# Small products between the memory chunks' large ones, and output projections as plain fp32 products, in a hybrid decoder layer on 8 cores

## The chip, the cores and the metric

The kernel runs on the 8 cores of one Trainium2 chip. Each core works alone on its share of the tokens; no data passes between cores. The metric is the device time of the slowest core in microseconds. The kernel before took 355.83 us (median of 3 runs, 355.77 to 356.71).

## The reference

One layer of a decoder with two branches. The prompt has 1024 positions of width 1024, the sample group 8 sequences of 4 positions.

```
h = x + W_out [ window attention with sinks(n1) ; gated group norm of retention(n1) ],  n1 = RMSNorm(x)
h = h + cross attention(RMSNorm(h), memK, memV)     4 heads of 256, 256 memory tokens
h = h + W_down relu(RMSNorm(h) W_up)^2              hidden width 4096
y = RMSNorm(h)
memK = RMSNorm(mem) W_xk,  memV = RMSNorm(mem) W_xv
```

All data and weights are fp32. Window attention has 8 heads of 64 over 128 positions, retention has 4 heads (64 for queries and keys, 128 for values) with a decaying state. Outputs are y, the windows' keys and values, the retention states, and memK and memV.

## The kernel before

**Tokens.** Each core takes 128 prompt positions and one sample sequence of 4 positions, so T = 132 columns. Activations lie transposed: 128 partitions by 8 blocks of the width by T columns.

**Weights.** All weights come in chunks of 1 MB ("kv", "q0", ..., 8 blocks by 256 output columns), in the order of `CHUNKS` (L46): the input projection, memory keys mk0 to mk3, memory values mv0 to mv2, out0 to out3, xq0 to xq3, mv3, xo0 to xo3, up0 to up15, and 16 chunks of the down projection. `slot` (L61) gives each chunk a place in SBUF: a ring of four buffers, and eight from the MLP on. SyncE issues the loads in the order of the list; `chunk` (L360) first waits until the chunk that held the place before has been used.

**Split products.** All chunks but the down projection's are used in split form. ScalarE copies the chunk to fp32r (`hi`, L501, the tile whi), VectorE subtracts that from the chunk and keeps the rest as bf16 (`lo`, L1152, the tile wlo). Both have three buffers. TensorE multiplies the high part by the high and low parts of the activations, 264 columns (L741), and the low part by a bf16 copy of the activations, 132 columns (L751). The activations are split too: `piece` and `residual_pieces` on ScalarE, `piece_lo` and `residual_lo` on VectorE. The down projection is a plain fp32 product (L1142), which TensorE runs as two instructions for each product.

**Order.** Nothing is scheduled by a planner: each engine's program is a list written by hand, and semaphores tie them. An instruction that waits holds up all that stands behind it on its engine. PSUM banks 0 to 3 are used as two pairs in turn (`bank_pair`, L326); `begin` (L722) makes a product wait until the result two units earlier has been read.

**The memory stage.** After g1 TensorE sums the squares of the memory tokens (L906), transposes values and keys of the retention (L911 to L918, "turns"), and then works through mk0 to mk3 and mv0 to mv2. A memory chunk has for each of two halves 16 products of fp32r with 256 columns (L927 and L928, or L942 and L943) and 8 of bf16 (L932 or L947). Groups of small plain products stand between these chunks: retention's inner products and the sample's scores (L956 to L967) ahead of mk1, retention's output and states and two turns (L973 to L988) ahead of mk2, the group norm's mean and the sample's attention output (L991 to L1003) ahead of mk3, the root's turns and the squares (L1006 to L1015) ahead of mv0. VectorE then forms the gate product (L1386 to L1392), which the second half of the output projection's input needs.

**Projections.** out0 to out3 (L1020) and xo0 to xo3 (L1121 to L1128) are split products of b_hl and b_bf. VectorE adds their two column halves to the residual one after the other (`added`, L1402). `first_two` (L1031) interleaves the first two chunks that follow a residual (xq0 and xq1, up0 and up1) with the sum for the norm. In VectorE's list `mem_kept` (L1195) reads out the memory values.

Of the kernel before, what the change touches and what calls it, by code (L numbers as in the profile page):

```python
# [53 lines left out]
MLP = C["up0"]  # L54
NATIVE = CHUNKS[C["dn0_0"]:]


KEPT = {"v0": 2 * N_RAW, "v1": 2 * N_RAW + 1}


def slot(c):  # L61

    if CHUNKS[c] in KEPT:
        return KEPT[CHUNKS[c]]
    if c < MLP:
        return sum(n not in KEPT for n in CHUNKS[:c]) % N_RAW
    i = (c - MLP) % (2 * N_RAW)
    return (MLP - len(KEPT) + i) % N_RAW if i < N_RAW else i


def before_in_slot(c):

    return [i for i in range(c) if slot(i) == slot(c)]
# [9 lines left out]
USED = {c: MM[USED_BY.get(c, c)] for c in CHUNKS}  # L83
# [7 lines left out]
def banks_read(name):  # L91
# [10 lines left out]
    if name.startswith("up"):  # L102
        return "up_summed", int(name[2:]) + 1
    first = {"ou": 0, "xo": 8, "dn": 16}[name[:2]]
    return "residual", first + 2 * (int(name[2]) if name.startswith("dn") else int(name[-1])) + 2
# [3 lines left out]
PIECES = (["own0", "own1", "prev0", "prev1", "att", "satt", "ret"] + [f"x{j}" for j in range(4)]  # L109
          + ["o0", "so0", "o1", "so1"] + [f"u{j}" for j in range(4)])  # L110
# [71 lines left out]
def layer(nc, io):  # L182
    with ExitStack() as ctx:
# [21 lines left out]
        b_hl, at_b = place("b_hl", [P, KB, 2, T], F32R)  # L205
        b_bf, at_bb = place("b_bf", [P, KB, T], BF16)
        prev_hl, _ = place("prev_hl", [P, KB, 2, P], F32R, at=at_b)
        prev_bf, _ = place("prev_bf", [P, KB, P], BF16, at=at_bb)
        v1raw, _ = place("v1raw", [P, KB, CW], F32, at=at_b)
# [55 lines left out]
        v0raw = inside("v0raw", [P, KB, CW], F32, 45056)  # L265
# [12 lines left out]
        hid = inside("hid", [P, DFF // P, T], F32, 0)  # L278
        raw_mlp = inside("raw_mlp", [P, N_RAW, KB, CW], F32, 16896)
# [54 lines left out]
        def raw_ready(c):  # L334
            return S(f"raw_loaded_{slot(c)}"), 16 * (len(before_in_slot(c)) + 1)

        def raw_of(c):
            if CHUNKS[c] in KEPT:
                return (v0raw if CHUNKS[c] == "v0" else v1raw)[:]
            return raw[:, slot(c)] if slot(c) < N_RAW else raw_mlp[:, slot(c) - N_RAW]  # L340
# [16 lines left out]
        def _(sp):  # L357
            weights = lambda name: "w_in" if name in _W_IN else "w_" + name[:3 if name.startswith("out") else 2]

            def chunk(name):  # L360
                c = C[name]
                held = before_in_slot(c)[-1:]

                for b in held:
                    if CHUNKS[b] in NATIVE:
                        sp.wait_ge(S("unit_done"), MM[CHUNKS[b]])
                    else:
                        sp.wait_ge(S("w_lo"), b + 1)
                if not held:

                    if c >= MLP:
                        sp.wait_ge(S("unit_done"), MM["xo0"])
                        sp.wait_ge(S("mem_stored"), 32)
                sp.dma_start(raw_of(c), io[weights(name)][chunk_at(name)]).then_inc(raw_ready(c)[0], 16)
# [53 lines left out]
            for name in CHUNKS[C["mk0"]:C["mk3"]]:  # L428
                chunk(name)
            sp.wait_ge(S("state_summed"), 2)  # L430
            sp.dma_start(kxT[:], io["cross_k"]).then_inc(S("cross_k_loaded"), 16)
            chunk("mk3")
# [3 lines left out]
            for name in CHUNKS[C["mv0"]:]:  # L436
                chunk(name)
# [9 lines left out]
        def _(pool):  # L447
# [29 lines left out]
            for j in range(4):  # L477
                pool.wait_ge(S("residual"), 2 * j + 2)
                squared(0, j)
            pool.wait_ge(S("unit_evacuated"), EV["mv3"])  # L480
            pool.dma_start(io["mem_v"], mv[0:OWN_MEM, 0, :]).then_inc(S("mem_stored"), 16)
            for j in range(4):
                pool.wait_ge(S("residual"), 8 + 2 * j + 2)
                pool.wait_ge(S("norm_summed"), 5)
                squared(1, j)
            for j in range(4):
                pool.wait_ge(S("residual"), 16 + 2 * j + 2)
# [7 lines left out]
        def _(act):  # L495
# [5 lines left out]
            def hi(name):  # L501
# [3 lines left out]
                if c >= N_SPLIT:  # L505
                    act.wait_ge(S("unit_done"), USED[CHUNKS[c - N_SPLIT]])
                copy(whi[:, c % N_SPLIT], raw_of(c)).then_inc(S("w_hi"), 1)
# [86 lines left out]
            act.wait_ge(S("win_kept"), 1)  # L594
            act.wait_ge(S("state_summed"), 2)
            piece(b_hl[:, 0:4, 0, 0:P], b_bf[:, 0:4, 0:P], zmix[:, 0:4, 0:P])
# [27 lines left out]
            act.wait_ge(S("s_kept"), 1)  # L624
            piece(b_hl[:, 0:4, 0, P:T], b_bf[:, 0:4, P:T], zmix[:, 0:4, P:T])
# [4 lines left out]
            hi("out0")  # L630
            act.wait_ge(S("mixed"), 1)
            piece(b_hl[:, 4:8, 0, :], b_bf[:, 4:8, :], zmix[:, 4:8, :])
            hi("out1")
            hi("out2")
            hi("out3")

            def residual_pieces(j, n, g):

                act.wait_ge(S("residual"), 8 * n + 2 * j + 2)
# [26 lines left out]
            def cross_piece(i):  # L666
                act.wait_ge(S("cross_out"), i + 1)
                piece(b_hl[:, 4 * i:4 * i + 4, 0, 0:P], b_bf[:, 4 * i:4 * i + 4, 0:P], cross_sums(i))

            hi("mv3")  # L670
            cross_exp(0)
            hi("xo0")
# [5 lines left out]
            hi("xo1")  # L678
# [4 lines left out]
            hi("xo2")  # L683
            for i in range(2):
                cross_piece(i)
# [31 lines left out]
        def _(pe):  # L717
# [4 lines left out]
            def begin(name, chunk=None):  # L722

                if chunk is not None:
                    pe.wait_ge(S("w_hi"), C[chunk] + 1)
# [898 lines left out]
```

## Time and profile before

| | |
|---|---|
| median of 3 runs | 355.83 us |
| the profiled execution | 356.58 us |
| its span, slowest core | 354.8 us (cores 351.1 to 354.8) |
| TensorE products (PE) busy | 329.5 us, 93% |
| VectorE (DVE) busy | 211.7 us, 60% |
| ScalarE (ACT) busy | 158.0 us, 45% |
| GpSimd (POOL) busy | 32.2 us, 9% |
| data moved | 78.30 MB, mean 221 GB/s |
| chain of waits, by engine | PE 73%, DVE 17%, ACT 3%, DMA 3%, issue 3% |

Times in the rows are microseconds from the start of the span, unless a column says ns. PE is TensorE's products, PEld its weight loads, which can overlap them. The ends of products are modelled, so the busy times of neighbours overlap; the distance between two starts is the surer measure. PEclk is the granted clock of TensorE as a share of 2.4 GHz; its two levels are 1.2 and 2.4 GHz.

### The profile page before, as it was taken

How to read it: one execution, taken by the hardware profiler on the slowest of the kernel's cores; microseconds unless marked ns; L12 is line 12 of the kernel's file. 1: busy time of each engine (PE TensorE's matmuls, PEld its weight loads, DVE VectorE, ACT ScalarE, POOL GpSimd, SP SyncE). 2: the span in 40 equal slices, each digit the busy share in tenths (PEclk: the TensorE clock that was granted, in tenths of full speed). 3: DMA queues.
4: the chain of work that ended last, by engine and by line, in shares of the span. 5: the costliest groups of instructions: out<-in, count | busy, mean ns of one | idle time of the engine just before them, and what ended most of it. 6: DMA issues, size and time to landing. Idle time of an engine off the chain costs nothing.

```text
span 354.8 us, 6370 instructions; the slowest of 8 cores (351.1 to 354.8 us)
## 1 busy us (share of the span) xinstructions
PE 329.5 (93%) x2726; PEld 303.9 (86%) x2726; DVE 211.7 (60%) x299; ACT 158.0 (45%) x230; POOL 32.2 (9%) x36
## 2 busy tenths in 40 slices
PE   7796999999998999999988899978799999999991
PEld 5686998899897897899988789978799999999990
DVE  1346387774195892279999996698999920000004
ACT  1455057473207543255487545779589720000001
POOL 0000000000920001000060000240000000111200
PEclk9699899999999986999999999999899999999998
DMA  6999449994307764340794658399999999992001
GB/s 100 335 334 329 179 116 310 290 344 172 118 17 200 274 229 157 120 125 11 261 307 163 259 197 257 126 292 324 342 345 339 347 336 345 346 314 103 2 2 61
DMA packets 13788, 78.30 MB, mean 221 GB/s; under 512 B 1784, under 2 KB 2304, under 8 KB 5824
## 3 DMA queue, kind: packets, MB, share of 16 engines
q1 hardware_dynamic: 13312, 77.21, 65.6%
q0 software_dynamic: 304, 0.66, 0.5%
q8 instruction: 22, 0.36, 0.5%
q10 hardware_dynamic: 144, 0.03, 0.1%
q14 instruction: 6, 0.05, 0.0%
HBM read 76.69 MB, written 1.33 MB: 220 GB/s over the span
## 4 chain that ended last, share of the span: by engine, by line
PE 73%; DVE 17%; ACT 3%; issue 3%; DMA 3%; POOL 1%; SPq 0%; DVEq 0%
PE ps L1142 16%; PE ps L741 14%; PE ps L751 7%; DVE wlo L1156 6%; PE ps L818 6%; PE ps L810 6%; PE ps L927 3%; DMA krg<-w_in 3%; PE ps L928 3%; PE ps L932 2%; DVE a_hl L1416 2%; PE ps L775 2%; PE ps L801 1%; PE ps L1060 1%; PE ps L1083 1%
## 5 line engine op out<-in xcount | busy, mean ns | idle before, releaser
L1156 DVE TENSOR_TENSOR wlo<-raw,whi 128x2048 bf16<-128x2048 f32 x34 | 77.5, 2285 | 11.9 <-ACT whi L499 11.7
L499 ACT ACTIVATE whi<-raw 128x2048 fp32r<-128x2048 f32 (+1 forms) x35 | 64.7, 1858 | 19.8 <-PE ps L751 10.1
L741 PE MATMUL ps<-a_hl,whi 128*128 128x264 f32 x448 | 64.0, 294 | 2.0 <-DVE tmp L1503 2.0
L741 PEld LDWEIGHTS ps<-a_hl,whi 128*128 128x128 f32 x448 | 57.7, 191 | 3.3 <-issue 2.7
L751 PE MATMUL ps<-a_bf,wlo 128*128 128x132 bf16 x448 | 32.3, 224 | 6.0 <-DVE wlo L1156 6.0
L1510 DVE TENSOR_TENSOR tmp<-ps,rstd 128x264 f32<-128x264 f32 x4 | 1.7, 433 | 54.2 <-PE ps L1142 54.2
L751 PEld LDWEIGHTS ps<-a_bf,wlo 128*128 128x128 bf16 x448 | 26.9, 99 | 8.2 <-DVE wlo L1156 4.5
L1142 PE MATMUL ps<-hid,raw 128*128 128x132 f32 x256 | 29.2, 276 | 0.0
L1142 PE MATMUL ps<-hid,raw_mlp 128*128 128x132 f32 x256 | 29.1, 276 | 0.0
L1142 PEld LDWEIGHTS ps<-hid,raw 128*128 128x128 f32 x256 | 29.0, 190 | 0.0
L1142 PEld LDWEIGHTS ps<-hid,raw_mlp 128*128 128x128 f32 x256 | 29.0, 190 | 0.0
L713 ACT ACTIVATE sq<-x 128x264 f32<-128x264 f32 x1 | 0.4, 423 | 56.9 <-DVE x L1512 56.9
L818 PE MATMUL ps<-pri_kw,pri_x 128*128 128x256 f32 x112 | 25.7, 382 | 0.0
L810 PE MATMUL ps<-krg,pri_xt 128*128 128x256 f32 x112 | 25.4, 381 | 0.0
L810 PEld LDWEIGHTS ps<-krg,pri_xt 128*128 128x128 f32 x112 | 20.9, 190 | 3.3 <-issue 0.3
L453 POOL TENSOR_TENSOR sq<-x 128x264 f32<-128x264 f32 x11 | 11.2, 1018 | 136.0 <-DVE x L1512 91.0
L818 PEld LDWEIGHTS ps<-pri_kw,pri_x 128*128 128x128 f32 x112 | 20.8, 190 | 2.6
L927 PE MATMUL ps<-mhi,whi 128*128 128x256 f32 x64 | 19.0, 326 | 0.4 <-ACT whi L499 0.4
L1156 DVE TENSOR_TENSOR wlo<-raw_mlp,whi 128x2048 bf16<-128x2048 f32 x8 | 18.3, 2290 | 1.2 <-ACT whi L499 1.1
L741 PE MATMUL ps<-b_hl,whi 128*128 128x264 f32 x128 | 17.7, 289 | 1.2 <-DVE x L1409 0.9
L928 PE MATMUL ps<-mlo,whi 128*128 128x256 f32 x64 | 18.2, 314 | 0.0
L741 PEld LDWEIGHTS ps<-b_hl,whi 128*128 128x128 f32 x128 | 16.1, 188 | 1.7 <-issue 1.6
(250 smaller groups left out, 502.3 us busy)
## 6 DMA issues: line engine op xcount, KB each, us to landing
raw<-w_up SPq DMA_DIRECT2D x8, 1024.0 KB, 10.7
raw_mlp<-w_up SPq DMA_DIRECT2D x8, 1024.0 KB, 14.3
raw<-w_dn SPq DMA_DIRECT2D x8, 1024.0 KB, 12.1
raw_mlp<-w_dn SPq DMA_DIRECT2D x8, 1024.0 KB, 11.2
raw<-w_in SPq DMA_DIRECT2D x5, 1024.0 KB, 15.2
raw<-w_mk SPq DMA_DIRECT2D x4, 1024.0 KB, 14.5
raw<-w_mv SPq DMA_DIRECT2D x4, 1024.0 KB, 6.4
raw<-w_out SPq DMA_DIRECT2D x4, 1024.0 KB, 6.3
```

Source lines behind the costliest of these rows:

```text
L453: pool.tensor_tensor(q, h, h, ALU.mult).then_inc(S("h_squared"), 1)
L499: return act.activation(out, in_, ACT.Copy, scale=scale)
L741: pe.matmul(ps[:, b + m, 0:w], whi[:, s, k, m * P:(m + 1) * P], hl[:, k0 + k].rearrange("p a t -> p (a t)"), start=first and k == 0, stop= ...
L751: mm = pe.matmul(ps[:, b + m, 0:w], wlo[:, s, k, m * P:(m + 1) * P], bf[:, k0 + k, :], start=False, stop=last and k == KB - 1, skip_group_ ...
L775: mm = pe.matmul(ps[:, bank, 0:w], ones, src[:, k, 0:w], start=i == 0, stop=i == len(blocks) - 1)
L810: mm = pe.matmul(ps[:, bank_pair(f"pk{n}"), 0:RH * RQ], pri_xt[n % 3][:, k, :], krg[:, k, :], start=k == 0, stop=k == KB - 1)
L818: mm = pe.matmul(ps[:, 4 + f // 2, f % 2 * 2 * P:(f % 2 + 1) * 2 * P], pri_x[n % 4][:, f * P:(f + 1) * P], pri_kw[n % 2][:], start=n == 0 ...
L927: pe.matmul(ps[:, b + m, 0:NM], w, mhi[:, k, :], start=k == 0, stop=False)
L928: pe.matmul(ps[:, b + m, 0:NM], w, mlo[:, k, :], start=False, stop=False)
L932: mm = pe.matmul(ps[:, b + m, 0:NM], wlo[:, s, k, m * P:(m + 1) * P], mbf[:, k, :], start=False, stop=k == KB - 1)
L1142: mm = pe.matmul(ps[:, b + i, 0:T], w[:, k, i * P:(i + 1) * P], hid[:, g * KB + k, :], start=g == 0 and k == 0, stop=g == 3 and k == KB - ...
L1156: dve.tensor_tensor(wlo[:, c % N_SPLIT], raw_of(c), whi[:, c % N_SPLIT].bitcast(F32), ALU.subtract).then_inc(S("w_lo"), 1)
```

## The change

There are five edits.

1. `mem_keys` and `mem_values` take generators of small products and issue one small product behind each large one. The turns go into mk0, the inner products and sample scores into mk1, retention's output and states into mk2, mean and sample output into mk3, root turns and squares into mv0. The norm sum over the memory tokens moves ahead of g1. On VectorE the low part of mk2 moves behind the inner products' decay.
2. out0 to out3 and xo0 to xo3 become plain fp32 products of the raw chunk with `zmix`, 132 columns. Their high and low parts and the splitting of their input go; ScalarE copies the cross attention's sums to `zmix`. VectorE adds one half of columns instead of two.
3. Split chunks are counted by their own index W; the three whi and wlo buffers no longer serve out and xo.
4. `slot` becomes `homes`: eight places, five of them in turn from mv0 to xo3 (the fifth is the room of v1's weights). up0 to up2 are loaded once mv3 is done, the rest from up3 on once the sample's scores are.
5. The lists of ScalarE and VectorE are closed up: the high parts of xq0 and xq1 stand where those of out0 to out3 stood, ahead of the first residual; likewise up0 and up1 ahead of xo0's.

```diff
+def homes():
+    at = {"v0": 7, "v1": 4}
+    ring = [n for n in CHUNKS if n not in at]
+    memory, mlp = ring.index("mv0"), ring.index("up0")
+    for names, cycle in ((ring[:memory], (0, 1, 2, 3)), (ring[memory:mlp], (4, 2, 3, 0, 1)), (ring[mlp:], (5, 6, 2, 7, 3, 0, 1, 4))):
+        at.update(zip(names, cycle * len(names)))
+    return at
...
             def chunk(name):
                 c = C[name]
-                held = before_in_slot(c)[-1:]
...
+                for b in before_in_home(name)[-1:]:
+                    if b in NATIVE:
+                        sp.wait_ge(S("unit_done"), MM[b])
                     else:
-                        sp.wait_ge(S("w_lo"), b + 1)
+                        sp.wait_ge(S("w_lo"), W[b] + 1)
...
+            for name in CHUNKS[C["mv2"]:C["up0"]]:
+                chunk(name)
+            sp.wait_ge(S("unit_done"), MM["mv3"])
+            chunk("up0")
+            chunk("up1")
+            chunk("up2")
+            sp.wait_ge(S("sx_scores"), 1)
+            for name in CHUNKS[C["up3"]:]:
                 chunk(name)
... ScalarE
             hi("mv2")
-            hi("out0")
-            act.wait_ge(S("mixed"), 1)
-            piece(b_hl[:, 4:8, 0, :], b_bf[:, 4:8, :], zmix[:, 4:8, :])
-            hi("out1")
-            hi("out2")
-            hi("out3")
+            hi("xq0")
+            hi("xq1")
...
             residual_pieces(0, 0, G_X)
-            hi("xq0")
-            residual_pieces(1, 0, G_X)
-            residual_pieces(2, 0, G_X)
-            hi("xq1")
-            residual_pieces(3, 0, G_X)
             hi("xq2")
+            for j in range(1, 4):
+                residual_pieces(j, 0, G_X)
...
-            hi("xo2")
+            hi("up0")
+            act.wait_ge(S("unit_done"), MM["out3"])
             for i in range(2):
-                cross_piece(i)
+                act.wait_ge(S("cross_out"), i + 1)
+                copy(zmix[:, 4 * i:4 * i + 4, 0:P], cross_sums(i)).then_inc(S("cross_kept"), 1)
                 act.wait_ge(S("sx_out"), i + 1)
-                piece(b_hl[:, 4 * i:4 * i + 4, 0, P:T], b_bf[:, 4 * i:4 * i + 4, P:T], sample_sums(i))
-            hi("xo3")
+                copy(zmix[:, 4 * i:4 * i + 4, P:T], sample_sums(i)).then_inc(S("cross_kept"), 1)
+            hi("up1")
... TensorE
+            def mem_keys(j, *between):
...
                 for m in range(2):
+                    steps = between[m]()
                     for k in range(KB):
                         w = whi[:, s, k, m * P:(m + 1) * P]
                         pe.matmul(ps[:, b + m, 0:NM], w, mhi[:, k, :], start=k == 0, stop=False)
+                        next(steps, None)
                         pe.matmul(ps[:, b + m, 0:NM], w, mlo[:, k, :], start=False, stop=False)
+                        next(steps, None)
...
-            mem_keys(0)
...
+            mem_keys(0, turns, nothing)
+            mem_keys(1, inner_products, nothing)
+            mem_keys(2, retention_out, states_added)
+            mem_keys(3, retention_mean, sample_out)
+            mem_values(0, retention_squares)
             mem_values(1)
             mem_values(2)
-            operand("ret")
-            for j in range(4):
-                own(f"out{j}", b_hl, b_bf)
+
+            def plain(name, src, blocks=range(KB)):
+
+                w, b = raw_of(C[name]), bank_pair(name)
+                if blocks[0] == 0:
+                    begin(name)
+                    pe.wait_ge(*raw_ready(C[name]))
+                for m in range(2):
+                    for k in blocks:
+                        mm = pe.matmul(ps[:, b + m, 0:T], w[:, k, m * P:(m + 1) * P], src[:, k, :], start=k == 0, stop=k == KB - 1, skip_group_check=True)
+                if blocks[-1] == KB - 1:
+                    mm.then_inc(S("unit_done"), 1)
+
+            pe.wait_ge(S("win_kept"), 1)
+            pe.wait_ge(S("s_kept"), 1)
+            plain("out0", zmix, range(KB // 2))
+            pe.wait_ge(S("mixed"), 1)
+            plain("out0", zmix, range(KB // 2, KB))
+            for j in range(1, 4):
+                plain(f"out{j}", zmix)
... VectorE
             lo("mv2")
-            dve.wait_ge(S("mixed"), 1)
-            piece_lo("ret", b_hl[:, 4:8, 1, :], zmix[:, 4:8, :], b_hl[:, 4:8, 0, :])
             mem_kept(1)
-            lo("out0")
-            lo("out1")
+            lo("xq0")
             mem_kept(2)
-            lo("out2")
+            lo("xq1")
...
             added("out0", 0, 0)
-            lo("out3")
             residual_lo(0, G_X, "x")
             added("out1", 0, 1)
+            residual_lo(1, G_X, "x")
             added("out2", 0, 2)
-            residual_lo(1, G_X, "x")
             residual_lo(2, G_X, "x")
-            lo("xq0")
             added("out3", 0, 3)
             residual_lo(3, G_X, "x")
-            lo("xq1")
...
             mem_kept(3)
-            lo("xo1")
-            cross_lo(0)
-            lo("xo2")
-            sample_lo(0)
-            cross_lo(1)
-            sample_lo(1)
+            lo("up0")
+            lo("up1")
             added("xo0", 1, 0)
...
+            lo("up2")
             added("xo3", 1, 3)
-            lo("up1")
             residual_lo(3, G_MLP, "u")
```

## Rows read from the trace of the kernel before

**Rows 1.** Cores view: span and mean granted TensorE clock of each core

```profile
core 2: 354.8 us, clock 0.962
...
core 7: 351.1 us, clock 0.970
```

**Rows 2.** Chain of waits: start us, us, engine, tile, line, instructions

```profile
223.44 1.98 PE ps L741 x16
225.42 0.95 PE ps L751 x16
...
288.36 57.67 PE ps L1142 x512
```

**Rows 3.** Timeline, TensorE, memory stage: start, us, line, out<-in [idle before <-releaser]

```profile
112.28 1.50 PE L720 MATMUL ps<-tab,zr 128*128 128x128 f32 x12 [1.02 <-ACT sq L523]
...
114.19 0.36 PE L927 MATMUL ps<-mhi,whi 128*128 128x256 f32 x1 [0.41 <-ACT whi L499]
...
130.42 0.38 PE L977 MATMUL ps<-inner_s,vrs 4*128 4x4 f32 x2
...
148.18 0.39 PE L927 MATMUL ps<-mhi,whi 128*128 128x256 f32 x1
...
153.83 0.38 PE L720 MATMUL ps<-tab,mem_rstd 128*128 128x128 f32 x2
154.05 1.06 PE L1014 MATMUL ps<-rsq,tab 128*128 128x264 f32 x4
```

**Rows 4.** Windows: length, busy time by engine, granted clock, DMA share, GB/s

```profile
122.00:144.00 22.00, 21.97 (x134) 18.46 (x133) 13.52 (x22) 8.86 (x12) 1.13 (x2) 0.77 0.46 158
252.00:256.00 4.00, 4.00 (x30) 3.89 (x29) 4.00 (x3) 2.79 (x4) 0.00 (x0) 0.57 1.01 334
```

**Rows 5.** Timeline, TensorE, output projections to cross scores

```profile
171.46 2.19 PE L741 MATMUL ps<-b_hl,whi 128*128 128x264 f32 x16
...
184.83 1.72 PE L741 MATMUL ps<-a_hl,whi 128*128 128x264 f32 x12
...
197.05 2.22 PE L1060 MATMUL ps<-mkT,xq 128*128 128x256 f32 x8 [0.95 <-DVE xq L1184]
```

**Rows 6.** Timeline, TensorE, mv3 to up6

```profile
210.81 1.05 PE L947 MATMUL ps<-wlo,mbf 128*128 128x256 bf16 x8
...
220.22 1.23 PE L741 MATMUL ps<-b_hl,whi 128*128 128x264 f32 x8
...
232.25 1.73 PE L741 MATMUL ps<-a_hl,whi 128*128 128x264 f32 x12
...
241.69 2.18 PE L741 MATMUL ps<-a_hl,whi 128*128 128x264 f32 x16
...
251.20 2.74 PE L741 MATMUL ps<-a_hl,whi 128*128 128x264 f32 x16 [2.00 <-DVE tmp L1503]
...
258.67 2.20 PE L741 MATMUL ps<-a_hl,whi 128*128 128x264 f32 x16
```

**Rows 7.** Timeline, VectorE, memory stage

```profile
119.96 0.43 DVE L1184 TENSOR_TENSOR zg<-zg,rstd 128x264 f32<-128x264 f32 x1
...
156.40 3.45 DVE L1167 RECIPROCAL rdev<-rdev 128x528 f32<-128x528 f32 x1 [1.40 <-ACT rdev L522]
...
165.55 2.28 DVE L1156 TENSOR_TENSOR wlo<-raw,whi 128x2048 bf16<-128x2048 f32 x1
...
168.37 0.48 DVE L1200 TENSOR_SCALAR mv<-ps,small 128x256 f32<-128x256 f32 x1
```

**Rows 8.** Timeline, ScalarE: high parts of mk1 to mk3

```profile
120.75 5.49 ACT L499 ACTIVATE whi<-raw 128x2048 fp32r<-128x2048 f32 x3
```

**Rows 9.** Groups of the page: line, engine, operation, forms, count | busy, mean ns

```profile
L741 PEld LDWEIGHTS ps<-a_hl,whi 128*128 128x128 f32 x448 | 57.7, 191 | 3.3 <-issue 2.7
```

**Rows 10.** Line 374 (SyncE), window 171 to 172: one load of 1 MB, w_xq

```profile
DMA to landing us min/median/max: 6.3/6.3/6.3
```

**Rows 11.** Timeline, VectorE: the second up chunk's sum

```profile
243.25 0.70 DVE L1503 TENSOR_REDUCE tmp<-ps 128x264 f32<-128x528 f32 x1
```

More of the change, by code:

```diff
@@ L51, with before_in_home @@
 WARM = 28
[L54 to L73, printed above, removed]
+NATIVE = [n for n in CHUNKS if n[:2] in ("ou", "xo", "dn")]
+W = {n: i for i, n in enumerate(n for n in CHUNKS if n not in NATIVE)}
+SPLIT = list(W)
+def homes():
[5 more added lines that the diff above has]
+    return at
+HOME = homes()
+def before_in_home(name):
+    return [n for n in CHUNKS[:C[name]] if HOME[n] == HOME[name]]
 UNITS = [(n, n if n in C else None) for n in (
@@ L103, in banks_read @@
         return "up_summed", int(name[2:]) + 1
[L104 to L110, printed above, removed]
+    if name.startswith("dn"):
+        return "residual", 8 + 2 * int(name[2]) + 2
+    return "residual", {"ou": 0, "xo": 4}[name[:2]] + int(name[-1]) + 1
+PIECES = ["own0", "own1", "prev0", "prev1"] + [f"x{j}" for j in range(4)] + [f"u{j}" for j in range(4)]
 PC = {n: i + 1 for i, n in enumerate(PIECES)}
@@ L427, in _ @@
             chunk("g1")
-            for name in CHUNKS[C["mk0"]:C["mk3"]]:
-                chunk(name)
+            for j in range(4):
+                chunk(f"mk{j}")
             sp.wait_ge(S("state_summed"), 2)
+            chunk("mv0")
+            chunk("mv1")
             sp.dma_start(kxT[:], io["cross_k"]).then_inc(S("cross_k_loaded"), 16)
-            chunk("mk3")
             sp.wait_ge(S("mem_hi"), 1)
@@ new lines, in states_added @@
+            def states_added():
+                for j in range(2):
+                    for k, v, c in ((krz, vrt, j), (krs, vrs, 2 + j)):
+                        for half in range(2):
+                            h, r = 2 * j + half, slice(half * RQ, (half + 1) * RQ)
+                            mm = pe.matmul(ps[r, 7, c * RV:(c + 1) * RV], k[:, h, :], v[:, h * RV:(h + 1) * RV], start=True, stop=True)
+                            if h == RH - 1 and c == 3:
+                                mm.then_inc(S("state_added"), 1)
+                            yield
+                pe.wait_ge(S("s_probs"), 1)
+                turn(ps[:, 6, 0:S32], ssc[:, 0:WIN])
+                yield
+                turn(ps[0:DT, 6, S32:2 * S32], ssc[:, WIN:]).then_inc(S("s_turned"), 1)
@@ L1023, in _ @@
+            pe.wait_ge(S("win_kept"), 1)
+            pe.wait_ge(S("s_kept"), 1)
+            plain("out0", zmix, range(KB // 2))
+            pe.wait_ge(S("mixed"), 1)
+            plain("out0", zmix, range(KB // 2, KB))
+            for j in range(1, 4):
+                plain(f"out{j}", zmix)
             ADDED = (0, 1, KB - 2, KB - 1)
@@ L1120, in _ @@
             sample_values(1)
-            for x in ("o0", "so0"):
-                operand(x)
-            begin("xo0", "xo0")
-            product("xo0", "xo0", b_hl, b_bf, blocks=range(KB // 2))
-            operand("so1")
-            product("xo0", "xo0", b_hl, b_bf, blocks=range(KB // 2, KB))
+            pe.wait_ge(S("cross_kept"), 2)
+            plain("xo0", zmix, range(KB // 2))
+            pe.wait_ge(S("cross_kept"), 4)
+            plain("xo0", zmix, range(KB // 2, KB))
             for j in range(1, 4):
-                own(f"xo{j}", b_hl, b_bf)
+                plain(f"xo{j}", zmix)
             first_two("up0", "up1", 2, "u")
```

269 lines of the change are left out of this document (128 added, 141 removed).

## The prediction

> **What bounds the kernel now.** I read the cores first: the slowest is core 2 at 354.8 us, the fastest core 7 at 351.1, and the one with the longer span has the lower mean clock, 0.962 against 0.970 [rows 1]. The profiled execution took 356.58 us, 1.8 us around its span, and stands 0.75 above the median of the runs shown, 355.83.
>
> Next the chain of waits, cut at the stages. It lies on TensorE (PE) 73% of the span. The down projection at its end is one unbroken piece, 57.67 us for 512 instructions of plain fp32 [rows 2]: 16 chunks of 1 MB at 3.60 us each. A chunk made from split operands (fp32r high part, then bf16 low part) takes 1.98 + 0.95 = 2.93 us in the same view [rows 2]. So PE is the bound where work is steady, and the change can win only where PE waits or runs at the low clock.
>
> There are three such places. In the memory stage (mk0 to mv2), PE waits 1.02 us ahead of the turns and 0.41 ahead of mk0 [rows 3], and from 122 to 144 us the granted clock averages 0.77 [rows 4]: (1 - 0.77) x 22 = 5.1 us lost, although PE is shown busy for 21.97 of 22. The stretch follows the small products of 4 and 64 rows. In the output projections out0 to out3 PE is nearly dense, 171.46 to 184.83 [rows 5]: 13.4 us for 11.7 of work. From xo3 to up6 it isn't: xo3 ends at 232.25, up2 begins at 241.69, up4 at 251.20 behind a 2.00 us wait for VectorE (DVE), and up6 at 258.67 [rows 6]; at 252 to 256 the clock is 0.57 [rows 4], (1 - 0.57) x 4 = 1.7 us more.
>
> **Memory stage, start.** The norm sum now precedes g1, so ScalarE's root and high part of mk0 lie beside g1. The turns move inside mk0. What stood between the sum and mk0 (1.02 + 1.50 + 0.41) goes from ahead of it: mk0 starts near 112.28 - 1.02 = 111.3 instead of 114.19, 2.9 us earlier [rows 3]. mk1 cannot follow at once. Its high part stands behind the second silu, which waits for g1's scaling on DVE (119.96 + 0.43 = 120.4) [rows 7], then one copy of 5.49/3 = 1.83 us [rows 8]. That queue starts with mk0's low part and so moves up by the same 2.8: mk1 starts at 119.9, not 122.7. mk0 with its turns is 5.65 + 1.5 = 7.15 long [rows 3], so PE is idle from 118.4 to 119.9.
>
> **Memory stage, the rest.** From 122.70 to 153.83 is 31.1 us, of which 5.1 is low clock. I take that back whole: half-size products now alternate with 256-column ones, and the low stretches of before stood behind runs of small ones alone. The inner products (about 2.6 us between mk0's end near 120.1 and 122.70, ahead of this stretch before) now come into it. As to hiding: a product of 4 rows and 4 columns takes 0.38 us for its two instructions [rows 3], nearly all weight load. Between big ones its first load can lie under a 256-column stream; the second and the next big product's own are exposed, as the first big product behind the small ones shows (0.39 us). Bounds: nothing hidden, or one load of 0.19 for each of the 28 products with 4 rows or columns, 5.3 us; I take 1.4, nearer the low end. So mv0 starts at 119.9 + 2.6 + 31.1 - 5.1 - 1.4 = 147.1. The two turns and two square sums come inside mv0 and end at about 148.9, instead of 155.1 (154.05 + 1.06) [rows 3]: 6.2 us earlier.
>
> What is late next is DVE. Root, reciprocal (from 156.40), gate product and then mv2's low part (165.55 + 2.28 = 167.8) hang on those sums [rows 7], 12.7 us behind them, and PE reaches that point after about 12.4 us. So the stage stays tied to DVE and everything moves with it: mv2's low part ends at L = 161.6 and out0 starts at 165.3 instead of 171.46 (-6.2).
>
> The Trainium skill ("TensorE: Matmul & The Clock Gate", Part 3, The mechanism) says a weight load overlaps running matmuls only when it goes to another row group. By that nothing would be hidden here and the stage would give back the 1.4 us. The trace bears it out only in part: 16 products of 264 columns take 1.98 us [rows 2], 0.124 each, although the load listed with each takes 0.19 [rows 9], so loads do overlap in the same rows.
>
> **Output projections.** Each chunk grows from 2.93 to 3.60, so 4 x 0.67 = 2.7 us. Gone are their high copies (1.83) and low parts (2.28), and DVE's second add; none was on the path by more than the 1.7 us of waits above. But the weight buffers are dealt out anew, and this I take as the main cost. xq0's weights go where mv2's were, so their load can be issued only at L; xq1's go where out0's were, so only when out0 is done. And in DVE's queue the low part of xq0 stands before the evacuation of mv2's banks, which out1 needs, and that of xq1 stands before the first residual add, which out2 needs. A lone load of 1 MB lands 6.3 us after issue [rows 10]. Counted from L:
> xq0's load is issued at +0.15, lands +6.45, high part to +8.3, low part to +10.6, mv2's two copies (0.48 each, one behind the other) [rows 7] to +11.6. out0 ran +3.65 to +7.25, so out1 waits 4.3 us. xq1's load goes at +7.4, lands +13.7, high +15.6, low +17.85, add +18.3. out1 ran +11.6 to +15.2, so out2 waits 3.1. out3 ends at +25.5; before it ended at 184.83 - 167.8 = +17.0. That is 8.5 us more, against 6.2 won: +2.3 so far. From there to the first cross scores (184.83 to 197.05, with a wait of 0.95 in it [rows 5]) I carry over 12.2 us: a wait on xq0's low part goes, one of about the same size comes, since the pieces of out1 and the add of out2 queue behind xq2's high part, whose load waits for out1.
>
> Low clock in these gaps: behind the wait of 2.00 us ahead of up4 the clock fell to half, for 1.7 us of loss [rows 4, 6]. Here 7.4 of 11 us are idle. Bounds: nothing, if the half-rate stretch falls in the gaps, to 5 us, if it stretches out1 (which delays xq2's load) and returns after the second gap. I take 2.0. The Trainium skill ("TensorE: Matmul & The Clock Gate", Why this matters for your kernels) warns of idle gaps between bursts of matmuls, that they send TensorE back to the half clock; by it the gaps cost as I count, without it the sum is 2.0 lower.
>
> **Cross attention to up6.** The attention itself is unchanged. up0's weights can be fetched only when mv3 is done (210.81 + 1.05 [rows 6]), land 6.3 to 6.5 us later, and their high copy now stands before the copies that feed xo0: 0.1 to 1.4 late, take +0.7. xo0 to up2 was 21.47 (220.22 to 241.69); now 4 x 3.60 + 2 x 2.93 + 0.9 for the norm's four plain products (3.60/16 each) = 21.2, if all its waits go: -0.3. up0 and up1's low parts are ready early and up2's stands before xo3's add, so I see none left. From up2 to up6: 16.98 before. DVE's second up sum stood at 243.25 [rows 11], 1.4 after it could, behind up2's low part; now it is prompt, so of the 3.6 us that up4 was late 2.2 stay. 4 x 2.93 + 2.2 = 13.9, -3.1; with the low clock at even odds +0.75. The weights of up4 to up7 are now loaded as xo0 to xo3 finish; that adds no wait. From up6 the 57.67 us and the tail stay as they are.
>
> **Sum.** -6.2 + 8.5 + 2.0 + 0.7 - 0.3 - 3.1 + 0.75 = +2.35. On the profiled execution 356.58 + 2.35 = 358.9; on the median of the runs 355.83 + 2.35 = 358.2 us.
>
> **Rivals.**
> 1 (faster): the small products are hidden far better than by 1.4. If all 5.3 us of the bound above go under the big streams, everything behind mk3 moves 3.9 us further: 354.3. For it: weight loads bound these products and loads do overlap. Against: the next big product's load is then exposed, and the DVE and ScalarE queues of this stage would be late. It decides from about 4.9 us hidden.
> 2 (no change): the waits in out1 and out2 come, but the half clock falls inside them and doesn't return at up4: 358.2 - 2.0 - 0.75 = 355.4. For it: one core of eight had little of the low clock and ended at 351.1 [rows 1].
> 3 (much slower): the low clock stretches out1, xq2's load leaves 3 us later, and PE waits again before xq0 and slows again: 358.2 + 3.3 = 361.5.
> 4 (the alternation costs): each switch from small to big exposes a load that was hidden; 48 switches of 0.09 us are 4.3, and the stage wins 1.9 instead of 6.2: 362.5.
>
> **Chances.** Forecast 0.44, rival 1 0.20, rival 2 0.18, rival 3 0.11, rival 4 0.07. The likeliest one's own range is 356.5 to 360.5; with the others the range is 353.4 to 361.8. What a measurement can tell from no change is 0.3%, about 1.1 us: faster 0.25 (rival 1, and the low ends of rival 2 and the forecast), within 0.18, slower 0.57.
>
> **What would show it.** In the new profile: mk1 begins near 119.9 and out0 near 165; clock 1.00 over 122 to 144; two PE gaps, about 4.3 us ahead of out1 (released by DVE's mv copy) and 3.1 ahead of out2 (released by the first add); DVE's low parts of xq0 and xq1 each waiting for ScalarE, and that for a DMA; a plain chunk at 3.60. I am wrong if PE is dense from out0 to out3, if out0 begins before 162 or after 168, or if low clock remains in the memory stage.

## The result, and the profile after

The changed kernel takes 373.24 us (median of 4 runs, 370.07 to 389.98) against 355.8; the ratio of the executions that can be compared is 1.046, 95% interval 1.039 to 1.054. Predicted were 358.2 us, in a range that ended at 361.8. So the sign was right and the size was not. The profiled execution took 370.07 us; every core is slower than the slowest of before [rows 1]:

```profile
core 0: 368.3 us, clock 0.948
...
core 6: 360.6 us, clock 0.967
```

(Some executions of every kernel here had a lower granted clock on one or both dies; ratios are formed without them, and of such an execution only cores of the other die are read.)

I cut the span of the slowest core at the first product of each stage, as in [rows 3, 5, 6]. The columns are us; "predicted" is what the prediction's sum implies.

| stage | before | after | difference | predicted |
|---|---|---|---|---|
| start of the span to mk1 | 122.70 | 119.20 | -3.5 | -2.8 |
| mk1 to out0 | 48.76 | 59.18 | **+10.4** | -3.4 |
| out0 to xq0 | 13.37 | 20.47 | +7.1 | +8.5 and 2.0 of clock |
| xq0 to the cross scores | 12.22 | 10.92 | -1.3 | 0 |
| cross scores to xo0 | 23.17 | 24.09 | +0.9 | +0.7 |
| xo0 to up0 | 12.03 | 16.08 | +4.1 | +2.4 |
| up0 to the down projection | 55.95 | 52.02 | -3.9 | -5.0 |

These add up to +13.8, and the spans differ by 13.5. The last two predicted entries split the text's -0.3, -3.1 and +0.75 at up0: four plain chunks are 14.4 against 12.03, and the rest, -5.0, is behind it. One stage holds the miss. The cores differ by some us in a stage, so the table holds for this one; where another core says something else, it is named below.

**Memory stage.** TensorE's timeline of after (start us, us, line, out<-in, partitions * columns of the weights, idle before and its releaser):

```profile
119.20 0.38 PE L918 MATMUL ps<-mhi,whi 128*128 128x256 f32 x1 [1.35 <-ACT whi L497]
119.51 0.49 PE L959 MATMUL ps<-zr 64*128 64x128 f32 x2
119.93 0.39 PE L920 MATMUL ps<-mlo,whi 128*128 128x256 f32 x1
120.25 0.19 PE L961 MATMUL ps<-zr 64*4 64x4 f32 x2
120.37 0.38 PE L918 MATMUL ps<-mhi,whi 128*128 128x256 f32 x1
...
133.66 0.36 PE L918 MATMUL ps<-mhi,whi 128*128 128x256 f32 x1
133.86 0.39 PE L979 MATMUL ps<-inner,vrt 128*128 128x128 f32 x2
134.00 0.36 PE L920 MATMUL ps<-mlo,whi 128*128 128x256 f32 x1
...
135.31 0.36 PE L918 MATMUL ps<-mhi,whi 128*128 128x256 f32 x1
...
141.69 0.38 PE L920 MATMUL ps<-mlo,whi 128*128 128x256 f32 x1
142.01 0.43 PE L996 MATMUL ps<-vrt,krz 128*64 128x128 f32 x2
142.37 0.39 PE L918 MATMUL ps<-mhi,whi 128*128 128x256 f32 x1
```

Read the distances between starts. A large product together with a small one of whole shape (128*128, L979) takes 134.00 - 133.66 = 0.34. With a small one whose weights fill only a part of the array it takes much more: 119.93 - 119.51 = 0.42 for the small one of 64 rows and 120.25 - 119.93 = 0.32 for the large one behind it; a pair of a large one and a small one with 64 columns takes 0.68 (142.37 - 141.69). The views by stretch (length, busy time by engine, granted clock, DMA share, GB/s) show that the low clock has not gone either:

```profile
124.00:128.00 4.00, 4.00 (x16) 2.67 (x16) 2.87 (x5) 0.05 (x1) 0.00 (x0) 0.50 0.72 289
...
119.20:178.38 59.18, 58.94 (x377) 48.75 (x378) 30.08 (x43) 15.47 (x20) 1.99 (x3) 0.86 0.39 141
```

Over mk1 to out0 it is 0.86, so (1 - 0.86) x 59.18 = 8.3 us are lost to it; before it was 0.89 of 48.76, 5.4 us. What is left, 50.9 against 43.4, is the length at full clock.

**Output projections.** TensorE waits twice, as forecast, first for mv2's evacuation, then for the first residual:

```profile
178.38 3.77 PE L1063 MATMUL ps<-zmix,raw 128*128 128x132 f32 x32
184.65 3.87 PE L1063 MATMUL ps<-zmix,raw 128*128 128x132 f32 x32 [2.51 <-DVE mv L1253]
191.63 7.47 PE L1063 MATMUL ps<-zmix,raw 128*128 128x132 f32 x64 [3.11 <-DVE x L1452]
```

The queues behind it. In ScalarE's timeline the high part of xq0 waits for its weights, as that of xq1 does from 187.00 on:

```profile
179.45 1.91 ACT L497 ACTIVATE whi<-raw 128x2048 fp32r<-128x2048 f32 x1 [14.19 <-DMA raw<-w_xq]
```

In VectorE's the low parts wait for those high parts, and what TensorE needs (mv2's copy, the first add) stands behind the low parts:

```profile
181.39 2.29 DVE L1207 TENSOR_TENSOR wlo<-raw,whi 128x2048 bf16<-128x2048 f32 x1 [5.84 <-ACT whi L497]
184.11 0.49 DVE L1253 TENSOR_SCALAR mv<-ps,small 128x256 f32<-128x256 f32 x1
188.94 2.29 DVE L1207 TENSOR_TENSOR wlo<-raw,whi 128x2048 bf16<-128x2048 f32 x1 [4.34 <-ACT whi L497]
191.15 0.42 DVE L1452 TENSOR_TENSOR x<-ps,x 128x264 f32<-128x264 f32 x1
```

The chain of waits of after (start us, us, what) names the same path, with the load of xq1, and the load of up0 that ends the cross attention:

```profile
182.17 4.80 DMA raw<-w_xq
...
224.66 6.65 DMA raw<-w_up
```

On this core the clock falls behind that wait, while xo0 to xo3 run ((1 - 0.79) x 8.00 = 1.7 us):

```profile
234.00:242.00 8.00, 8.00 (x57) 8.00 (x58) 4.83 (x5) 4.38 (x8) 0.63 (x1) 0.79 0.93 281
```

It did so on two of the eight cores (16.1 and 15.9 us from xo0 to up0); the other six took 14.4.

### The profile page after: what moved, and what is told of

It is laid out like the page before. It is cut to its first block, busy times and chain, and to the rows that moved or that the text cites. A ratio compares the mean times of both kernels' runs of the same rounds, so it can differ in the third digit from the quotient of the medians.

```text
span 368.3 us, 6315 instructions; the slowest of 8 cores (360.6 to 368.3 us)
## 1 busy us (share of the span) xinstructions
PE 341.9 (93%) x2726; PEld 313.6 (85%) x2726; DVE 186.6 (51%) x276; ACT 140.6 (38%) x212; POOL 27.9 (8%) x36
## 4 chain that ended last, share of the span: by engine, by line
PE 75%; DVE 10%; DMA 6%; ACT 4%; issue 3%; SPq 0%; DVEq 0%; ACTq 0%
PE ps L1192 16%; PE ps L722 14%; PE ps L1063 7%; PE ps L732 6%; PE ps L791 6%; PE ps L799 6%; PE ps L920 3%; PE ps L918 3%; DVE wlo L1207 3%; DMA krg<-w_in 3%; ACT whi L497 2%; PE ps L925 2%; DMA raw<-w_up 2%; DMA raw<-w_xq 1%; PE ps L782 1%
## 5 line engine op out<-in xcount | busy, mean ns | idle before, releaser
L1207 DVE TENSOR_TENSOR wlo<-raw,whi 128x2048 bf16<-128x2048 f32 x36 | 82.3, 2286 | 32.6 <-ACT whi L497 32.3
L1192 PE MATMUL ps<-hid,raw 128*128 128x132 f32 x512 | 57.8, 276 | 0.0
L1192 PEld LDWEIGHTS ps<-hid,raw 128*128 128x128 f32 x512 | 57.7, 190 | 0.0
L1063 PE MATMUL ps<-zmix,raw 128*128 128x132 f32 x256 | 31.4, 286 | 6.3 <-DVE x L1452 3.1
L1063 PEld LDWEIGHTS ps<-zmix,raw 128*128 128x128 f32 x256 | 30.8, 199 | 6.8 <-DVE x L1452 3.3
L920 PE MATMUL ps<-mlo,whi 128*128 128x256 f32 x64 | 22.2, 362 | 0.0
L451 POOL TENSOR_TENSOR sq<-x 128x264 f32<-128x264 f32 x11 | 6.9, 626 | 144.8 <-DVE x L1539 90.9
L918 PEld LDWEIGHTS ps<-mhi,whi 128*128 128x128 f32 x64 | 14.3, 223 | 3.3 <-ACT whi L497 1.6
L939 PE MATMUL ps<-whi,mhi 128*128 128x256 f32 x64 | 16.7, 298 | 0.0
L941 PE MATMUL ps<-whi,mlo 128*128 128x256 f32 x64 | 16.0, 284 | 0.0
```

Of the source, the lines that this page charges most:

```text
L918: pe.matmul(ps[:, b + m, 0:NM], w, mhi[:, k, :], start=k == 0, stop=False)
L920: pe.matmul(ps[:, b + m, 0:NM], w, mlo[:, k, :], start=False, stop=False)
L939: pe.matmul(ps[:, b + m, 0:CW], mhi[:, k, c], whi[:, s, k, :], start=k == 0, stop=False)
L941: pe.matmul(ps[:, b + m, 0:CW], mlo[:, k, c], whi[:, s, k, :], start=False, stop=False)
L1063: mm = pe.matmul(ps[:, b + m, 0:T], w[:, k, m * P:(m + 1) * P], src[:, k, :], start=k == 0, stop=k == KB - 1, skip_group_check=True)
L1192: mm = pe.matmul(ps[:, b + i, 0:T], w[:, k, i * P:(i + 1) * P], hid[:, g * KB + k, :], start=g == 0 and k == 0, stop=g == 3 and k == KB - ...
```

## The experiments

**Theory A**: a small product whose weights fill only part of the array, between two large ones, costs time of its own, which grouped it doesn't. Rival **B**: the alternation only makes results and queues late. **C**: the out stage's gap is queue order. The kernels below start from the changed one unless said otherwise.

**1. Small products in groups again**

```diff
-            mem_keys(0, turns, nothing)
-            mem_keys(1, inner_products, nothing)
+            together(turns)
+            mem_keys(0, nothing, nothing)
+            together(inner_products)
+            mem_keys(1, nothing, nothing)
...
```

> The changed kernel with edit 1 undone: the small products stand again in groups ahead of mk0, mk1, mk2, mk3 and mv0, in the order of before; the norm sum stays ahead of g1, all else is as changed. Theory A (switching between whole-array products and ones that use part of the array costs about 0.2 us each way, so alternation costs): from mk1's start to out0's start the changed kernel took 59.3 us on its slowest core and before 48.8; here it falls back to 48 to 50, and the time is some 9 to 11 us below the changed kernel, near 360 to 363 us. Rival B (the stage is longer because of the granted clock or the VectorE list, not of the alternation): the stretch stays above 55 us and the time above 367.

362.1 us, ratio 1.013 (1.007 to 1.020). mk1 to out0 falls from 59.2 to 46.2 on the slowest core, so 13 us of that stage are edit 1, of which some 2.5 are the inner products, which now stand ahead of mk1. The time falls by only 11; on that core the out stage grew to 23.8:

```profile
164.97 3.77 PE L1074 MATMUL ps<-zmix,raw 128*128 128x132 f32 x32
172.22 6.62 PE L1074 MATMUL ps<-zmix,raw 128*128 128x132 f32 x32 [3.49 <-DVE mv L1264]
...
188.77 0.48 PE L722 MATMUL ps<-a_hl,whi 128*128 128x264 f32 x2 [2.09 <-issue]
```

That is the prediction's rival 3: out1 at low clock (6.62 instead of 3.87), and a gap before xq0. Core 7 of the same run had none of it, with a stage of 20.7.

**2. Only whole-shape small products between the large ones**, the rest grouped (for this retention's output for the sample, with its weights of 4 rows, goes in a group of its own ahead of the rest; the turns in mk0, half of which have weights of 4 columns, stay between); **3. only the others between**

```diff
 2:
+            together(inner_products)
+            mem_keys(1, nothing, nothing)
+            mem_keys(2, retention_out, nothing)
+            together(states_added)
 3:
+            mem_keys(1, inner_products, nothing)
+            together(retention_out)
+            mem_keys(2, nothing, states_added)
...
```

> The changed kernel, but only small products that use all 128 rows and 128 columns of the array (turns, half of retention's output, the mean, root turns and squares) stand between the large ones; those with 4 or 64 rows or 64 or 32 columns stand in groups. Theory A (only a switch to a part of the array costs): nearly all of the loss goes, the stretch from mk1 to out0 is 48 to 51 us, time within 2 us of e1_grouped. Rival C (any alternation exposes weight loads, whatever the shape): the stretch keeps a share of the loss, about half of it, 53 to 55 us.

> The changed kernel, but only the small products that use part of the array (inner products and sample scores, states, sample output) stand between the large ones; turns, retention's output, mean, root turns and squares stand in groups. Theory A: the loss stays, stretch from mk1 to out0 56 to 60 us, time within 3 us of the changed kernel (370 to 374). Rival C: about half of the loss goes, stretch 53 to 55 us.

Kernel 2: 365.0 us, ratio 1.023 (1.019 to 1.026), mk1 to out0 46.8 on seven of eight cores, within the 43.2 to 47.6 of kernel 1. At full clock that is 44.9 against 42.3 to 43.2, and the difference is one wait for mv2's low part (core 5):

```profile
160.53 1.74 PE L946 MATMUL ps<-wlo,mbf 128*128 128x256 bf16 x8 [1.96 <-DVE wlo L1216]
```

The time is 2.9 us above kernel 1, where at most 2 were expected. Of the 5.9 between the slowest cores of the two profiled executions, 2.2 lie ahead of mk1 and 1.7 in xo (16.1); the out stage takes 24.2, with out1 stretched as in kernel 1. Kernel 3: 374.5 us, ratio 1.050 (1.046 to 1.054), mk1 to out0 58.6 to 60.4. The loss goes with the part-filled weights; whole-shape ones neither gain nor lose.

**4. Edit 1 alone, on the kernel before**

```diff
+            pe.wait_ge(S("mem_squared"), 2)
+            norm_sum(mem_sq, NM, range(KB // 2))
...
+            mem_keys(1, inner_products, nothing)
+            mem_keys(2, retention_out, states_added)
...
```

> Edit 1 alone on the kernel before: small products between the large ones of mk0 to mv0, norm sum ahead of g1, mk2's low part behind the decays; weights, buffers and output projections as before. Theory A (alternation itself costs): mk0 and mk1 start 3 us earlier, mk1 to out0 takes 57 to 60 us instead of 48.8, and the time is 361 to 365 us against 355.8. Rival B (the loss comes from the new buffers or counts of the changed kernel): mk1 to out0 stays below 51 us and the time at or below 356.

364.1 and 366.3 us, ratio 1.025 (1.019 to 1.031). On four cores of the profiled execution mk1 to out0 takes 57.5 to 60.5, and out 13.4, xq 12.3, up 55.9 stay as before. On core 2:

```profile
120.69:179.73 59.04, 58.59 (x376) 48.33 (x377) 32.84 (x46) 20.68 (x26) 1.99 (x3) 0.86 0.30 103
```

So edit 1 loses some 9 us by itself, and no other edit is needed for it.

**5. The size of one switch.** In a kernel with grouped small products and both queues in order (kernel 7 below), 32 more plain products of 128 columns were put in, between mv1's and mv2's large ones, and in a second kernel in two groups. Their results aren't used.

```diff
+                for rows, cols in shapes:
+                    for _ in range(8):
+                        pe.matmul(ps[0:cols, 7, 0:P], ones[0:rows, 0:cols], ones[0:rows, :], start=True, stop=True)
+                        yield
...
+            mem_values(1, lambda: probes((P, P), (P, P // 2)))
+            mem_values(2, lambda: probes((P // 2, P), (P // 2, P // 2)))
```

> The mended kernel (e5_mended) with 32 extra plain products on the table of ones, whose results nothing reads, 128 columns each, one behind each of the first eight large products of each half of mv1 and mv2: in mv1 128x128 of the array (128 rows, 128 columns), then 128x64; in mv2 64x128, then 64x64. Large products alone start 0.117 us apart. Theory A (a product on a part of the array is not prepared while the one before runs, and neither is the whole-array one behind it): large plus extra take about 0.34 us in the first eight and 0.65 to 0.70 in the other 24, so the extras cost 0.23 and 0.55 each. Rival C (only weight loads count): all four kinds take the same within 0.1 us.

> The same 32 extra products in groups: 8 of 128x128 and 8 of 128x64 ahead of mv1, 8 of 64x128 and 8 of 64x64 ahead of mv2, nothing between large ones. Theory A: in a group a product of one shape costs 0.22 to 0.25 us on the whole array and 0.35 to 0.42 on a part of it, so grouping saves 0.15 to 0.3 us for each part-array product against e8_probe and next to nothing for a whole-array one. Rival C: the same saving for all four kinds.

Their total times aren't comparable, as the clock was low elsewhere; I read stretches at clock 1.00. Between large products (core 1):

```profile
151.65 0.36 PE L940 MATMUL ps<-whi,mhi 128*128 128x256 f32 x1
151.85 0.38 PE L1069 MATMUL ps<-tab 128*128 128x128 f32 x2
151.99 0.37 PE L942 MATMUL ps<-whi,mlo 128*128 128x256 f32 x1
...
157.54 0.39 PE L940 MATMUL ps<-whi,mhi 128*128 128x256 f32 x1
157.86 0.43 PE L1069 MATMUL ps<-tab 128*64 128x128 f32 x2
158.22 0.39 PE L942 MATMUL ps<-whi,mlo 128*128 128x256 f32 x1
...
164.19 0.38 PE L942 MATMUL ps<-whi,mlo 128*128 128x256 f32 x1
164.50 0.49 PE L1069 MATMUL ps<-tab 64*128 64x128 f32 x2
164.92 0.38 PE L940 MATMUL ps<-whi,mhi 128*128 128x256 f32 x1
```

In groups (core 3; the first line counts the products with 128 and with 64 columns together, the third all those with 64 rows):

```profile
152.05 3.84 PE L1069 MATMUL ps<-tab 128*128 128x128 f32 x32
155.82 0.39 PE L940 MATMUL ps<-whi,mhi 128*128 128x256 f32 x1
...
161.63 3.94 PE L1069 MATMUL ps<-tab 64*128 64x128 f32 x32
165.49 0.39 PE L940 MATMUL ps<-whi,mhi 128*128 128x256 f32 x1
```

A large product alone takes 0.12 (16 of 264 columns in 1.98 us [rows 2]). A pair is 0.34 with a whole-shape product, 0.68 with 64 columns, 0.73 with 64 rows; so the small one adds 0.22, 0.56, 0.61. In groups the mean is (155.82 - 152.05)/16 = 0.236 for the first two kinds and (165.49 - 161.63)/16 = 0.241 for those with 64 rows; I had expected 0.35 to 0.42 for part-filled ones there. Alternation is free for whole shapes and costs 0.3 to 0.4 us for each part-filled one, more than it takes in a group. The loss sits on both sides: the small one takes 0.36 to 0.42 instead of about 0.24, the large one 0.31 instead of 0.12.

In the layer's own products the price depends on the kind, as some are dear in a group too. The inner products ahead of mk1, in the kernel of experiment 7 (core 5):

```profile
114.60 0.49 PE L960 MATMUL ps<-zr 64*128 64x128 f32 x2
115.01 0.19 PE L962 MATMUL ps<-zr 64*4 64x4 f32 x2
115.13 0.49 PE L960 MATMUL ps<-zr 64*128 64x128 f32 x2
...
117.12 0.38 PE L919 MATMUL ps<-mhi,whi 128*128 128x256 f32 x1
```

Two of them take 115.13 - 114.60 = 0.53 here. In the changed kernel two of them and two large ones take 120.37 - 119.20 = 1.17, less 0.24 for the large ones 0.93. So each pays 0.2 for standing between. Retention's output and the states, in kernel 1 (core 7, clock 1.00):

```profile
124.34 0.47 PE L979 MATMUL ps<-inner,vrt 128*128 128x128 f32 x2
...
125.52 0.47 PE L979 MATMUL ps<-inner,vrt 128*128 128x128 f32 x2
...
127.94 0.44 PE L996 MATMUL ps<-vrt,krz 128*64 128x128 f32 x4
...
129.40 0.27 PE L701 MATMUL ps<-tab,ssc 32*128 32x32 f32 x2
```

Four products of retention's output, one of them with 4 rows, take 125.52 - 124.34 = 1.18 in the group; with four large ones between them 135.31 - 133.66 = 1.65 in the changed kernel, less 0.48 for those 1.17. They lose nothing: in their own group the one with 4 rows stands between whole shapes already. The eight states take (129.40 - 127.94)/8 = 0.18 each in the group and 0.68 - 0.12 = 0.56 between large ones, so each pays 0.38. One kind breaks the rule. The turns of the sample's columns in mk0 have weights of 4 columns and cost no more than whole ones (changed kernel, core 0):

```profile
110.93 0.36 PE L920 MATMUL ps<-mlo,whi 128*128 128x256 f32 x1
111.13 0.27 PE L701 MATMUL ps<-tab,zr 128*4 128x128 f32 x1
111.15 0.36 PE L918 MATMUL ps<-mhi,whi 128*128 128x256 f32 x1
```

The pair takes 0.22, and 111.38 - 111.15 = 0.23 with a turn of whole shape. Turns are one instruction each, the plain products two; whether that is the reason no run shows.

**6. Queues in order, alternation kept**: on VectorE xq0's low part behind both mv2 copies and xq1's behind the third add, the high parts of ScalarE to match (first kernel); and also up0's high part behind the copies that feed xo0 (second)

```diff
             mem_kept(1)
-            lo("xq0")
             mem_kept(2)
-            lo("xq1")
+            lo("xq0")
...
             added("out2", 0, 2)
+            lo("xq1")
... ScalarE, second kernel only
-            hi("up0")
             act.wait_ge(S("unit_done"), MM["out3"])
...
+            hi("up0")
             hi("up1")
```

> The changed kernel with only the lists around out0 to out3 reordered (mv2's banks read ahead of xq0's low part, xq1's low part behind the third residual add, xq1's and xq2's high parts later), the small products still between the large ones, up0's order as changed. Queue theory: out0 to xq0 falls from 20.5 to 14.3 to 15 us, the rest stays: time 6 us or a little more below the changed kernel, 363 to 367 us. Rival D (PE waits there for late weights whatever the order): out0 to xq0 stays above 18 us, time within 2 us of 372.

> The changed kernel with the small products still alternating, only the out stage's and up0's queue entries reordered. If the two causes are separate and add up: out stage 14.3 us and xo stage 14.4, memory stage unchanged at 56 to 60 (mk1 to out0), the time 370.5 - 6.2 - 2 = 362 to 364 us. Rival (the out stage's waits only hide what the memory stage's late queues would cost anyway): 367 to 371, the gain of the out stage turning up as waits in xq or xo.

All six executions of the first had a low clock on one or both dies (378.9 to 380.9 us), so its time says nothing. In the profiled one out0 to out3 take 14.3 on all eight cores, which is C. The second ran at 363.2 us, ratio 1.017 (1.014 to 1.021), 10 us under the changed kernel: out 14.3 on all cores, cross to xo0 23.2 (24.1), xo 14.4 (16.1), mk1 to out0 56.3 to 59.2 unchanged. So the two causes add up, and none hid the other.

**7. Both queues in order and the small products grouped** (the edits of 1 and 6), run twice

> Both causes taken away: small products in groups as in e1_grouped, and the lists of ScalarE and VectorE reordered so that nothing waits behind the late weights of xq0, xq1 and up0: mv2's banks are read ahead of xq0's low part, xq1's low part stands behind the third residual add, xq1's high part behind the second residual's pieces, xq2's behind the fourth's, up0's high part behind the copies of the cross attention. Theory: the stretch from out0's to xq0's start falls from 20.6 to 14.5 to 15.5 us, the plain products' own 14.4; xo0 to up0's start about 14.5 to 15.5; time 349 to 352 us, below the kernel before (355.8). Rival D (plain products are late for another reason, for instance their own weights): out0 to xq0 stays above 17 us and the time above 354.

> The same kernel as e5_mended, run again for an interval (grouped small products, the out stage's queues reordered, up0's high part behind the cross copies). Theory (alternation of whole-array and part-array products costs some 12 us in the memory stage, queue order some 7 us in the out stage): 350 to 353 us, ratio to before 0.98 to 0.99, mk1 to out0 46 to 48 us, out stage 14.3, xo stage 14.4. Rival (the low time seen once for this kernel was a lucky low-clock pattern, and the edits are no gain by themselves): 355 to 358, ratio 1.00.

Two of its 11 executions took 351.6 and 349.8 us, against 354.9 to 358.0 of the kernel before beside them: 1 to 2% less. In the other nine one or both dies had a low clock (365 to 369 us), in the kernel before one of 18. Two executions give no interval, and as it ran most often this version isn't faster; why it meets that clock so often is open. The out stage is one piece (core 5):

```profile
163.30 14.57 PE L1075 MATMUL ps<-zmix,raw 128*128 128x132 f32 x128
```

**8. Fewer switches**: as the second kernel of 6, but four small products behind every fourth large one

```diff
+            def in_fours(steps):
+                while True:
+                    for _ in range(3):
+                        yield
+                    for _ in range(4):
+                        next(steps, None)
+                    yield
...
-                    steps = between[m]()
+                    steps = in_fours(between[m]())
```

> Both queues reordered as in e7_both_queues, and the small products issued four at a time behind every fourth large one instead of one behind each. The same products in the same chunks, but about a quarter of the switches between large and small. If the cost lies in each switch (some 12 us in all against grouped ones), three quarters of it goes: mk1 to out0 from 59.0 to about 50 us, the time from 363.2 to about 354. Rival (the small products are dearer, or their results come later, simply by standing inside the chunks): mk1 to out0 stays at 57 to 60 and the time at 361 to 365.

All six executions had a low clock on one or both dies and took 370.3 to 371.8 us, far from the 354 expected, so the time doesn't bear the expectation out. In the profiled one cores 2 and 3 ran without it (spans 350.6 and 347.7): mk1 to out0 is 49.9 on both, against 56.3 to 59.2; over all eight cores it is 47.0 to 50.0. The windows from mk1 to out0, each from its own kernel. Kernel 6, second (core 0):

```profile
117.31:176.28 58.97, 58.74 (x377) 48.20 (x377) 29.98 (x43) 15.47 (x20) 1.99 (x3) 0.86 0.38 129
```

Kernel 8 (core 3):

```profile
115.88:165.82 49.94, 49.70 (x377) 44.18 (x377) 29.98 (x43) 15.48 (x20) 1.99 (x3) 0.93 0.46 154
```

Kernel 1 (core 7), with no low clock at all:

```profile
117.56:160.72 43.16, 43.16 (x359) 39.68 (x357) 29.30 (x43) 14.57 (x20) 1.99 (x3) 1.00 0.53 170
```

Length times clock gives the length at full clock: 50.7 alternating, 46.4 in fours, 43.2 in groups. Against the groups that is 7.5 us, and with a quarter of the switches 3.2. Of each, 2.5 isn't the switch: in groups the inner products run ahead of mk1 (114.60 to 117.12 above), where they are not in this window and fill the time in which TensorE otherwise waits for mk1's high part. What remains is 5.0 against 0.7, each good to some 0.3, as the clock is given to 0.01: it falls with the number of switches, by somewhat more than the three quarters expected. Over the 28 part-filled products between mk1 and out0, 5.0 is 0.18 each, between the 0, 0.2 and 0.38 read above. The rest of the difference is clock: (1 - 0.86) x 58.97 = 8.3, (1 - 0.93) x 49.94 = 3.5, and 0. B falls: in the alternating kernel TensorE is busy 58.74 of 58.97 us and waits for nobody, and a late queue could have shown only as a wait, as it did for 1.96 us in kernel 2.

## Why the prediction was wrong

- **Start**: right. mk0 began at 110.7 (111.3 forecast), mk1 at 119.2 (119.9), held by its high part with TensorE idle for 1.35 (1.5).
- **"As to hiding ... I take 1.4"**: this step failed. I priced the alternation as a gain with bounds of 0 and 5.3 us, so the range of this term excluded a loss, though I had written that the next large product's load is exposed. At full clock the kernel before needs 43.4 + 2.6 for the inner products = 46.0 from mk1, after 50.9: a loss of 4.9, 6.3 off. Rival 4 was this mechanism, with 0.09 us for each of 48 switches and a chance of 0.07. Measured are 0 for the whole-shape products, 0 to 0.38 and 0.18 on average for a part-filled one of this kernel, and 0.3 to 0.4 in the probe. I had used the duration of 0.39 of the first large product behind the small ones [rows 3] as the sign of one exposed load, and then not charged it at each switch.
- **"of which 5.1 is low clock. I take that back whole"**: this step failed too. 8.3 us were lost instead of none; over the cores of three alternating kernels (after, 4, and the second of 6) 5.1 to 10.3. I assumed that large products between small ones keep the clock up; it fell to its lower level, 0.50, behind the 64-row ones that alternate from 119.5 on. Low clock in this stage was the prediction's own sign of being wrong. These two steps, 6.3 + 8.3 = 14.6, cover the 13.8 us by which the stage was off; the forecast had left about 0.8 for VectorE's path in it.
- **The stage stays tied to VectorE**: right, and it carried the loss on: out0 began 3.7 us behind mv2's low part, as forecast (178.38; that part ended at 174.7).
- **Out stage**: right in its mechanism and in both releasers. The waits were 2.5 and 3.1 (4.3 and 3.1), since xq0's weights landed 4.8 us after issue, not 6.3 [rows 10]. The +2.0 for the clock was nothing on seven of eight cores and 2.0 on core 7 (22.5 us); rival 3's course, out1 at low clock, came in kernels 1 and 2 instead, with 3.3 to 3.7 us.
- **xq to the cross scores**: taken as unchanged, came out 1.3 shorter on this core. On three others it took 12.4, as before, so the core decides here; I did not take this apart.
- **up0's high part**: +0.9 (0.7 taken), but the low clock behind that wait, 1.7 us in xo on two cores, was not in the sum. The second kernel of experiment 6 has neither.
- **First two up chunks**: 249.94 - 233.86 = 16.1, less the 1.7 of clock, is the 14.4 of four chunks at 3.60, and in the stage of up the low clock is the difference between 52.0 and the 50.5 of cores without it. Forecast -5.0, measured -3.9.

The Trainium skill ("TensorE: Matmul & The Clock Gate", Part 3, The mechanism) says that a weight load overlaps running products only when its row group differs. By that no load would hide behind a large product here, in either order. The runs agree with it only in part: whole shapes in the same rows overlap (0.12 us a product, with a load of 0.19 [rows 9]), and what made products dearer was a change between whole and part-filled weights, of rows as of columns, except with the turns. Why the chip does so no run here shows.

## What to carry to other kernels

Before small products are put between large ones, look at the shape of their weights. Whole-shape ones cost the same anywhere; plain part-filled ones belong in groups. A group that stands where TensorE waits anyway, as the inner products ahead of mk1, fills that wait too. The distance from the first large product behind a change of shape to the next shows what is paid at each change.

When buffers are dealt out anew, walk each engine's list and ask, for each instruction that waits for a load, what stands behind it: the misplaced high and low parts of xq0 and xq1 cost more here (6.2 us) than the eight plain chunks that they came with (8 x 0.67 = 5.4).

## What was not expected of the hardware

- A large product of 256 columns takes 0.12 us behind its like, and 0.31 behind a product of part-filled weights; a product of 64 rows costs 0.61 between large ones and 0.24 in a group of its like.
- In the changed kernel the granted clock is 0.50 at 124 to 128, in the alternating stretch, although TensorE is shown busy for 4.00 of 4.00 us.
- The loss to the clock between mk1 and out0 comes in steps: over the cores of kernels 1 and 7 it is 0, 1.8, 3.2 or 5.2 us, and over those of the changed kernel, 4 and the second of 6 5.1, 6.9, 8.3 or 10.3. So cores that do the same work differ by whole low stretches, and one core's row isn't the measure of a stage.
